# The first modulation group in two column parts of 2 KB rows, with TensorE's four steps kept

## The chip, the cores and the metric

The kernel runs on one core of one Trainium2 chip. The metric is the device time of one execution in microseconds (us); lower is better. Three runs of the kernel before took 1268.62, 1269.05 and 1270.79 us, so the median is 1269.05.

## The reference

The reference is a small diffusion backbone of two layers over 256 latent and 256 context tokens with a model width of 1024. Each layer is a token mixer (a bidirectional state space mixer in layer 0, differential attention in layer 1) followed by a mixture of experts. Every sub-layer works on a normalised and modulated input. Cut to what the change touches:

```
mod_l = (silu(c) @ ada_w[i] + ada_b[i])          # ada_w: (2, 1024, 6144), float32
mod_c = (silu(c_ctx) @ ada_w[i] + ada_b[i])
sh1, sc1, g1, sh2, sc2, g2 = split(mod_l, 6)     # each 1024 wide; the same for mod_c
hl = rmsnorm(xl, norm1_g[i]) * (1 + sc1) + sh1
hc = rmsnorm(xc, norm1_g[i]) * (1 + csc1) + csh1
zxbcdt = hl @ ssd_w_in                           # layer 0: the first use of hl and hc
```

The opening of the kernel needs only `sh1` and `sc1` of layer 0, that is columns 0 to 2047 of `ada_w[0]`: 8 MB of the matrix. All data is float32.

## The kernel before, in words

Five engines run programs of their own and meet on semaphores. Data is kept with the 1024 model columns as 8 blocks (k) of 128 partitions: `hT[:, k, :]` holds block k of all 512 tokens, transposed.

The opening loads x and ctx, normalises them, transposes them to `hT` and modulates `hT` in place. The modulation is computed in four parts (h = 0 to 3). Part h yields shift and scale for the columns h\*256 to h\*256+255, which are the blocks k = 2h and 2h+1 of `hT`. For each part TensorE (`ada_part_tensor`) first puts the bias into a bank of PSUM (`ada_bias_rows`, line 301, 8 matmuls), waits for the part's weights (`wait_full`) and then runs 64 matmuls (line 331: 8 blocks k by 4 column pieces j; j = 0, 1 are the shift, j = 2, 3 the scale). VectorE copies the result (438), TensorE transposes it (432), VectorE turns it into columns (445, 446), and ScalarE (460) and VectorE (462) modulate the two blocks of `hT`. TensorE then uses these two blocks at once: in `fused_tensor` it runs, for each h, the dt projection of the part before (806), the first conv projection for k = 2h, 2h+1 (910), the next part's reduction (`ada_part_tensor(h + 1)`), and the second projection for the same blocks (910) around the next part's transpose. After part 3 the dt values are transposed and the projections go on without a break between them.

The weights of part h come from `ada_first_sync(h)`: two loads of 1 MB on SyncE's queue (line 291), one for the shift columns and one for the scale columns, each of 256 columns, so the rows in memory are 1 KB long. A part fills slot h of `ring` (a slot is 4096 floats in each of 128 partitions). Each load adds 16 to the semaphore `full[h]`; `wait_full(pe, h, 1)` waits for 32.

The order of the work is written out by hand. SyncE issues, in this order: the identity (252), x (255), part 0 (291), the first half of the columns of conv group 0 (`group_weights_sync(0, 0)`, 727, 1 MB, rows of 1 KB), part 1, the dt weights and three small rows (715 to 718), parts 2 and 3, the other half of conv group 0, two constant triangles (249), conv group 1 (162, 2 MB in rows of 2 KB) and then loads that wait for TensorE's progress (from 731 on). ScalarE's queue brings ctx and the small vectors.

Of the kernel before, what the change touches and what calls it, by code (L numbers as in the profile page):

```python
# [22 lines left out]
P = 128  # L23
D = 1024
KD = D // P
TT = 4
T = TT * P
NB = 512
# [68 lines left out]
def backbone(nc, x, c, ctx, c_ctx, ada_w, ada_b, norm1_g, norm2_g,  # L97
# [4 lines left out]
    with es:  # L102
# [3 lines left out]
        def sem(name):  # L106
            return es.enter_context(nc.semaphore(name))
# [21 lines left out]
        def carve(base, at, *shape):  # L129
            n = int(np.prod(shape))  # L130
            v = base[:, at:at + n]
            if len(shape) == 2:
                v = v.rearrange("p (a b) -> p a b", a=shape[0])
            if len(shape) == 3:
                v = v.rearrange("p (a b c) -> p a b c", a=shape[0], b=shape[1])
            return v

        def slot(s, a):
            flat = ring[:, s, :] if s < SLOTS else {SLOTS: arena[:, 4096:8192], SLOTS + 1: hT[:, :, :].rearrange("p k t -> p (k t)"), NINTH: arena[:, 0:4096], SPARE: spare[:, :]}[s]
            return flat.rearrange("p (a b) -> p a b", a=a)  # L140
# [10 lines left out]
        full = [sem(f"slot{s}_full") for s in range(SLOTS + 3)]  # L151
# [33 lines left out]
        def filled(s, fill):  # L185

            return 16 * moe0.end_fills[NINTH] + 48 * fill if s == SPLIT else 16 * fill

        def wait_full(pe, s, fill):

            pe.wait_ge(full[s], filled(s, fill) + (48 if s == SPLIT else 16))
# [12 lines left out]
        def blocks(w, c0, n=NB):  # L204

            return w[:, c0:c0 + n].rearrange("(k p) n -> p k n", p=P)
# [9 lines left out]
        c_sil = carve(Xflat, 0, KD, 32)  # L216
# [30 lines left out]
        def consts_sync(sp):  # L247
            for dst, src in ((tri_up, up_d), (tri_lo, lo_d)):
                sp.dma_start(dst, src).then_inc(consts_in, 16)

        def load_ident(eng):
            eng.dma_start(ident[:, :], id_d).then_inc(x_in[0], 16)

        def load_x(eng, n):
            eng.dma_start(xa[:, 2 * n:2 * n + 2, :], (ctx, x)[n][0].rearrange("(t p) n -> p t n", p=P)).then_inc(x_in[n], 16)
# [32 lines left out]
        def ada_first_sync(sp, h):  # L288

            for v_ in range(2):  # L290
                sp.dma_start(slot(h, 2 * KD)[:, v_ * KD:(v_ + 1) * KD, :], blocks(ada_w[0], v_ * D + h * 2 * P, 2 * P)).then_inc(full[h], 16)

        def ada_part_psum(h, j):

            return psum[32 * j:32 * j + 32, 7, h * P:(h + 1) * P]

        def ada_bias_rows(pe, h):

            for j in range(4):
                c0 = (j // 2) * D + h * 2 * P + (j % 2) * P  # L300
                pe.matmul(ada_part_psum(h, j), ident[0:6, 0:1].broadcast_to([6, 32]), ada_rows[0:6, c0:c0 + P], start=True, stop=False)
# [22 lines left out]
        def ada_part_tensor(pe, h):  # L324

            ada_bias_rows(pe, h)
            wait_full(pe, h, 1)
            for k in range(KD):
                for j in range(4):
                    c0 = (j % 2) * P  # L330
                    m = pe.matmul(ada_part_psum(h, j), c_sil[:, k, :], slot(h, 2 * KD)[:, KD * (j // 2) + k, c0:c0 + P],
                                  start=False, stop=(k == KD - 1))
            m.then_inc(ada_done, 1)

# [379 lines left out]
        def dt_loads(eng):  # L714
            eng.dma_start(w_dt, w_in[:, IN_DT:IN_DT + 64].rearrange("(k p) n -> p k n", p=P)).then_inc(w_dt_in, 16)
            for dst, v in ((dt_bias, ssd_dt_bias), (expA, ssd_a_log)):
                eng.dma_start(dst, row(v[0].rearrange("d h -> (d h)"))).then_inc(w_dt_in, 16)
            eng.dma_start(d_skip, row(ssd_d[0])).then_inc(w_dt_in, 16)

        def group_weights_sync(sp, n, half=None):  # L720

            src = blocks(w_in, 2 * INNER + n * NB)
            if half is None:
                load(sp, 4 + n, src, KD)
            else:
                part = slice(half * 2 * P, (half + 1) * 2 * P)
                sp.dma_start(slot(4 + n, KD)[:, :, part], src[:, :, part]).then_inc(full[4] if half else cw_in[0], 16)
# [525 lines left out]
        def wout_sync(sp):  # L1253
            sp.wait_ge(ada_used, IN_WALK + 1)
            wout_load(sp, 1, 1, 1, off_mm, NT)
            sp.wait_ge(mod_out, 32 * (WALKED - 1))
            sp.dma_start(X[:, 0:2, :], ctx[0].rearrange("(t p) n -> p t n", p=P)).then_inc(x_back, 16)
            sp.wait_ge(v_ready, NT)
            sp.wait_ge(ada_used, IN_WALK + 2)
            for cd in range(2):  # L1260
                sp.dma_start(GB[:, cd, :], mod_row(0, 2, cd)).then_inc(gate_in, 16)
            wout_load(sp, 0, 0, 1, ada_used, IN_WALK + 5)
            sp.wait_ge(y_scale, SUMSQ_MM)
            sp.wait_ge(yT_ready, NT)
            sp.dma_start(X[:, 2:4, :], x[0].rearrange("(t p) n -> p t n", p=P)).then_inc(x_back, 16)
            border_sync(sp, 7)
# [1495 lines left out]
        def att_small_sync(sp):  # L2762

            for dst, src in ((rope.rearrange("p t a d -> p t (a d)"), rope_d.rearrange("(t p) a d -> p t (a d)", p=P)),
                             (gains[:, 0].rearrange("p m d -> p (m d)"), row(da_q_norm[0].rearrange("m d -> (m d)"))),
                             (gains[:, 1].rearrange("p m d -> p (m d)"), row(da_k_norm[0].rearrange("m d -> (m d)"))),
                             (sub_g, da_sub_norm[0].rearrange("(e o) -> e o", o=1)),
                             (lqk[:, 0, :], row(da_lam_q[0].rearrange("m d -> (m d)"))),
                             (lqk[:, 1, :], row(da_lam_k[0].rearrange("m d -> (m d)")))):
                sp.dma_start(dst, src).then_inc(A["small_in"], 16)  # L2770
# [361 lines left out]
        @block.sync  # L3132
        def _(sp):
            load_ident(sp)
            load_x(sp, 1)
            ada_first_sync(sp, 0)
            group_weights_sync(sp, 0, 0)
            ada_first_sync(sp, 1)
            dt_loads(sp)
            ada_first_sync(sp, 2)  # L3140
            ada_first_sync(sp, 3)
            group_weights_sync(sp, 0, 1)
            consts_sync(sp)
            group_weights_sync(sp, 1)
            fused_sync(sp)
            wout_sync(sp)
            moe0.norm.load(sp, lambda e: None)
            moe0.router_load(sp)
            att_small_sync(sp)
            sp.wait_ge(mod_out, 32 * WALKED)  # L3150
            mod_b_sync(sp)
            stored = [(moe0.row_stored[j], 16 * (TT // 2)) for j in range(2)]
            moe0.sync_first(sp, 0, ([(ada_used, PIECES)], [(wo_mm, TT)], [], [(wo_mm, 2 * TT)], [], [(wo_mm, 2 * TT + 1)], []))
            moe0.sync_first(sp, SLOTS + 1, ([moe0.scored()], stored + [(moe0.s["h_T_mm"], 2)]))
            moe0.sync_rest(sp)
            sp.wait_ge(*moe0.used(*moe0.holder[NINTH]))
            sp.wait_ge(*moe0.routed("LAST"))
            moe0.gates_load(sp)
            moe0.sync_more(sp)
            att_sync(sp)  # L3160
            k_used = (A["qkv_mm"], 20)
            moe1.sync_first(sp, 1, ([k_used], [], [], [], []))
            sp.wait_ge(A["o_mm"], LT * DA_H)
            moe1.norm.load(sp, lambda e: None)
            moe1.router_load(sp)
            moe1.sync_first(sp, 9, ([(A["oT_mm"], 2), (A["o_sums"], 4)],))
            moe1.sync_first(sp, 6, ([(A["out_mm"], 3)], [(A["out_mm"], 4)], [(A["out_added"], 4), (norm_s["sumsq"], moe1.norm.at["sumsq"] + LT)]))
            moe1.gates_load(sp)
            moe1.sync_rest(sp)
            moe1.sync_more(sp)  # L3170
            for m, (c0, c1) in enumerate(cols_ for _, cols_ in TAIL_PARTS[1]):
                for t in range(LT):
                    sp.wait_ge(moe1.s["summed"], moe1.at["summed"] + 4 * (moe1.ng - 1) + 2 * m + t + 1)
                    sp.dma_start(out[0, t * P:(t + 1) * P, c0:c1], X[:, 2 + t, c0:c1]).then_inc(out_stored, 16)
            sp.wait_ge(out_stored, 16 * 3 * LT)
# [127 lines left out]
```

## Time and profile before

| What | Value |
|---|---|
| Median of three runs | 1269.05 us (1268.62 to 1270.79) |
| The profiled execution's own time | 1267.69 us |
| Its span, first to last instruction | 1265.9 us |
| TensorE busy | 1221.6 us, 96% |
| VectorE, ScalarE, GpSimd busy | 599.4, 375.4, 240.2 us |
| Mean granted TensorE clock | 0.997 |
| Bytes moved by DMA | 348.00 MB, 275 GB/s on average |

In the rows, PE is TensorE's matmuls, PEld its weight loads, DVE VectorE, ACT ScalarE, POOL GpSimd, SP SyncE (SPq its queue of transfers). A row of the timeline gives start, duration, engine, line, operation, result<-operands, shape and count, and in brackets the idle time before it with what ended it. A row of the stretches gives start:end, length, the busy time of each engine shown with its count of instructions, the granted TensorE clock (1.00 is full), the share of time for which the 16 DMA engines were busy, and GB/s. A row of the waits gives who waited for whom: us in total, times, longest. A row of the DMA issues gives the transfer, KB each and us from issue to landing. A row of the queues gives packets, MB and the share of 16 engines.

### The profile page before, as it was taken

What the parts mean: (1) busy time and instruction counts of PE and PEld (TensorE: products, weight loads), DVE (VectorE), ACT (ScalarE), POOL (GpSimd) and SP (SyncE); (2) the same over time, 40 slices, a digit from 0 to 9 for tenths busy, and PEclk for the clock granted to TensorE, in tenths of its full rate; (3) what the DMA queues carried; (4) which work ended last, traced back from release to release, by engine and by line L of the source; (5) the groups of instructions that cost most, each with busy time, mean ns of one, the idle gap of its engine ahead of it and who ended that gap; (6) DMA issues with size and microseconds to landing.
All of it is one profiled execution on the core that took longest, in us unless ns stands there. A gap on an engine that the chain in (4) does not pass through costs nothing. (4 is left out here: it accounts for less than half of the span.)

```text
span 1265.9 us, 15175 instructions
## 1 busy us (share of the span) xinstructions
PE 1221.6 (96%) x6031; PEld 584.6 (46%) x6031; DVE 599.4 (47%) x920; ACT 375.4 (30%) x709; POOL 240.2 (19%) x192
## 2 busy tenths in 40 slices
PE   5999999999999999999999999899999899999997
PEld 4444454554555444573333333444445555444423
DVE  2457476676786323461111111857667655232223
ACT  3335667666687001111100100320116521000000
POOL 1002355546556300000000001220200300000000
PEclk9999999999999999999999999999999999999999
DMA  9544544565316963389999999976248346999997
GB/s 307 180 138 150 199 158 143 206 211 181 130 61 252 355 246 149 154 329 426 425 428 427 427 428 417 392 289 221 78 178 345 128 180 255 426 425 428 425 423 276
DMA packets 87312, 348.00 MB, mean 275 GB/s; under 512 B 9697, under 2 KB 40849, under 8 KB 70465
## 3 DMA queue, kind: packets, MB, share of 16 engines
q1 hardware_dynamic: 81984, 328.92, 66.8%
q10 hardware_dynamic: 2743, 9.11, 1.8%
q0 software_dynamic: 2512, 8.97, 1.8%
q8 instruction: 49, 0.80, 0.3%
q14 instruction: 24, 0.20, 0.0%
HBM read 337.81 MB, written 9.17 MB: 274 GB/s over the span
## 5 line engine op out<-in xcount | busy, mean ns | idle before, releaser
L1933 PE MATMUL psum<-ring,arena 128*32 128x512 f32 (+2 forms) x1280 | 311.8, 596 | 1.7 <-DVE arena L2264 1.6
L910 PE MATMUL psum<-hT,ring 128*128 128x512 f32 x384 | 171.7, 598 | 1.7 <-ACT hT L460 1.7
L1933 PEld LDWEIGHTS psum<-ring,arena 128*32 128x32 f32 (+2 forms) x1280 | 95.4, 126 | 157.6 <-issue 153.6
L2870 PE MATMUL psum<-ring,hT 128*128 128x512 f32 x320 | 139.4, 593 | 1.0 <-ACT hT L2628 1.0
L1278 PE MATMUL psum<-ring 128*128 128x512 f32 x256 | 114.1, 602 | 0.8 <-issue 0.8
L922 PE MATMUL psum<-hT,ring 128*128 128x512 f32 x256 | 112.5, 592 | 0.0
L910 PEld LDWEIGHTS psum<-hT,ring 128*128 128x128 f32 x384 | 70.6, 190 | 86.2 <-issue 84.6
L2870 PEld LDWEIGHTS psum<-ring,hT 128*128 128x128 f32 x320 | 59.9, 190 | 74.1 <-issue 72.5
L1134 DVE SCALAR_TENSOR_TENSOR arena<-arena,X 128x512 f32<-128x512 f32 x96 | 87.9, 916 | 3.4
L1933 PE MATMUL psum<-arena 128*64 128x512 f32 (+1 forms) x256 | 88.4, 594 | 0.0
L1933 PE MATMUL psum<-spare,arena 128*64 128x512 f32 (+1 forms) x192 | 84.8, 594 | 0.0
L2200 ACT ACTIVATE arena<-psum 128x512 f32<-128x512 f32 x17 | 18.1, 1068 | 203.8 <-PE psum L1933 203.8
L1072 ACT ACTIVATE ring<-ring,dts 128x128 f32<-128x128 f32 x256 | 76.5, 388 | 0.5
L1278 PEld LDWEIGHTS psum<-ring 128*128 128x128 f32 x256 | 48.3, 192 | 60.9 <-issue 59.7
L922 PEld LDWEIGHTS psum<-hT,ring 128*128 128x128 f32 x256 | 47.4, 190 | 53.6 <-issue 53.6
L2249 DVE TENSOR_TENSOR arena<-arena,psum 128x512 f32<-128x512 f32 x17 | 18.1, 1065 | 107.6 <-PE psum L1933 107.6
L1230 POOL TENSOR_TENSOR arena<-arena 128x512 f32<-128x512 f32 x15 | 43.3, 2888 | 80.0 <-DVE arena L1181 80.0
L1933 PE MATMUL psum<-hT,arena 128*32 128x512 f32 (+2 forms) x160 | 56.4, 594 | 0.1
L2955 ACT ACTIVATE arena<-psum 128x512 f32<-128x512 f32 x20 | 11.9, 597 | 114.3 <-PE psum L2870 114.3
L1220 POOL TENSOR_TENSOR arena<-arena,dts 128x512 f32<-128x512 f32 x32 | 37.6, 1195 | 32.2 <-ACT arena L1054 32.2
L1211 POOL TENSOR_TENSOR ring<-ring,arena 128x512 f32<-128x512 f32 x16 | 20.4, 1273 | 117.1 <-ACT ring L1065 115.0
L548 ACT ACTIVATE arena<-X 128x1024 f32<-128x1024 f32 x10 | 10.6, 1059 | 102.4 <-DVE X L1343 82.6
(383 smaller groups left out, 1705.5 us busy)
## 6 DMA issues: line engine op xcount, KB each, us to landing
ring<-in_moe_w_up SPq DMA_DIRECT2D x20, 2048.0 KB, 17.7
ring<-in_moe_w_down SPq DMA_DIRECT2D x19, 2048.0 KB, 21.0
ring<-in_moe_w_gate SPq DMA_DIRECT2D x18, 2048.0 KB, 13.8
ring<-in_ssd_w_in SPq DMA_DIRECT2D x18, 1024.0 KB, 8.0
ring<-acs_d SPq DMA_DIRECT2D x16, 1024.0 KB, 4.8
spare<-in_ada_w SPq DMA_DIRECT2D x16, 1024.0 KB, 5.0
arena<-in_ada_w SPq DMA_DIRECT2D x27, 512.0 KB, 5.6
ring<-in_da_w_in SPq DMA_DIRECT2D x6, 2048.0 KB, 15.9
```

The source lines that it names most:

```text
L910: mm = pe.matmul(psum[:, bank, :], w_[:, k, c0:c0 + P], hT[:, k, :], start=(k == 0), stop=(k == KD - 1))
L922: mm = pe.matmul(psum[:, 1, :], zw[b % 2][:, k, (i % 2) * P:(i % 2 + 1) * P], hT[:, k, :], start=(k == 0), stop=(k == KD - 1))
L1072: m = act.activation(x_, x_, ACT.Relu, scale=-1.0, bias=ebias[:, b:b + 1])
L1134: ins = v.scalar_tensor_tensor(out=o, in0=u_[:, :, tap:tap + SEG], scalar=cols[:, t_:t_ + 1], in1=o, op0=ALU.mult, op1=ALU.add)
L1211: pool.tensor_tensor(out=ec[:, 0:2], in0=ec[:, 0:2], in1=c4[:, 0:2].broadcast_to([P, 2, 2, P]), op=ALU.mult).then_inc(ec_ready, 1)
L1220: pool.tensor_tensor(out=XW[:, :, n, :].rearrange("p c (h e) -> p c h e", h=2), in0=xtok[:, i % 2].rearrange("p c (h e) -> p c h e", h=2), ...
L1230: step(pool.tensor_tensor(out=ysq, in0=z_, in1=z_, op=ALU.mult))
L1278: mm = pe.matmul(psum[:, wout_bank(n), :], yT[:, k, t * P:(t + 1) * P], slot((4 + k // KD, k // KD)[half], KD)[:, k % KD, :], start=(k == ...
L1933: mm = pe.matmul(psum[rows, dst, :], lhsT[:, k, rows], weight(s_, a, k, part), start=(k == 0), stop=(k == a - 1))
L2200: act.activation(by_down(u[:, n % 2, :]), as_made(psum[:, 2, :]), ACT.Silu).then_inc(s["silu"], 1)
L2249: v.tensor_tensor(out=by_down(u[:, j, :]), in0=by_down(u[:, j, :]), in1=as_made(psum[:, 3, :]), op=ALU.mult).then_inc(s["u_ready"], 1)
L2870: mm = pe.matmul(psum[:, 4 + m_ % 2, :], hT[:, k, t * P:(t + 1) * P], slot(qkv_slot[n], KD)[:, k, :], start=(at_k == 0), stop=(at_k == KD ...
```

## The change

`ada_first_sync(h)` is now called for h = 0 and h = 2 only. A call loads the columns of two parts: 512 columns of the shift into slot h and 512 columns of the scale into slot h + 1, each as two loads of 1 MB (four blocks k each), with rows of 2 KB. The order on SyncE's queue becomes: x, group one (4 MB), half of conv group 0, the dt weights, group two (4 MB), the other half, the constants, conv group 1. TensorE keeps its four parts; each now waits for both slots of its pair and picks its 256 columns out of the 512.

```diff
         def ada_first_sync(sp, h):
             for v_ in range(2):
-                sp.dma_start(slot(h, 2 * KD)[:, v_ * KD:(v_ + 1) * KD, :], blocks(ada_w[0], v_ * D + h * 2 * P, 2 * P)).then_inc(full[h], 16)
+                src = blocks(ada_w[0], v_ * D + h * 2 * P, NB)
+                for k0 in (0, KD // 2):
+                    sp.dma_start(slot(h + v_, KD)[:, k0:k0 + KD // 2, :], src[:, k0:k0 + KD // 2, :]).then_inc(full[h + v_], 16)
 ...
         def ada_part_tensor(pe, h):
             ada_bias_rows(pe, h)
-            wait_full(pe, h, 1)
+            pair = h - h % 2
+            for v_ in range(2):
+                wait_full(pe, pair + v_, 1)
             for k in range(KD):
                 for j in range(4):
-                    c0 = (j % 2) * P
-                    m = pe.matmul(ada_part_psum(h, j), c_sil[:, k, :], slot(h, 2 * KD)[:, KD * (j // 2) + k, c0:c0 + P],
+                    c0 = (h % 2) * 2 * P + (j % 2) * P
+                    m = pe.matmul(ada_part_psum(h, j), c_sil[:, k, :], slot(pair + j // 2, KD)[:, k, c0:c0 + P],
                                   start=False, stop=(k == KD - 1))
 ...
             ada_first_sync(sp, 0)
             group_weights_sync(sp, 0, 0)
-            ada_first_sync(sp, 1)
             dt_loads(sp)
             ada_first_sync(sp, 2)
-            ada_first_sync(sp, 3)
             group_weights_sync(sp, 0, 1)
```

## Rows read from the trace of the kernel before

**Rows 1.** Stretches, TensorE alone: busy us (instructions), clock, DMA share, GB/s.

```profile
60.00:110.00 50.00, 48.56 (x164) 1.00 0.50 172
```

**Rows 2.** Waits of SyncE's queue, 0 to 80 us.

```profile
SPq L731 <- PE psum L910: 28.3, 1, 28.3
```

**Rows 3.** Timeline of the opening, parts 0 and 1.

```profile
18.31 0.42 PE L301 MATMUL psum<-arena,ident 6*32 6x128 f32 x8
18.66 1.69 PEld L331 LDWEIGHTS psum<-ring,X 128*32 128x32 f32 x64 [0.20 <-issue]
...
23.11 1.95 PE L910 MATMUL psum<-hT,ring 128*128 128x512 f32 x4 [1.75 <-ACT hT L460]
...
25.73 1.95 PE L331 MATMUL psum<-ring,X 128*32 128x128 f32 x64 [0.32 <-DMA ring<-in_ada_w]
```

**Rows 4.** Timeline of the opening, parts 2 and 3.

```profile
33.88 1.95 PE L331 MATMUL psum<-ring,X 128*32 128x128 f32 x64 [0.89 <-DMA ring<-in_ada_w]
...
40.72 0.42 PE L301 MATMUL psum<-arena,ident 6*32 6x128 f32 x8
...
41.16 1.95 PE L331 MATMUL psum<-ring,X 128*32 128x128 f32 x64
```

**Rows 5.** Waits of TensorE over the whole span.

```profile
PE psum L331 <- DMA ring<-in_ada_w: 1.2, 2, 0.9
```

**Rows 6.** Timeline of SyncE's queue: four of its issues.

```profile
2.32 2.96 SPq L291 DMA_DIRECT2D ring<-in_ada_w  x1
5.33 4.25 SPq L727 DMA_DIRECT2D ring<-in_ssd_w_in  x1
...
23.61 2.22 SPq L291 DMA_DIRECT2D ring<-in_ada_w  x1
...
27.97 2.83 SPq L291 DMA_DIRECT2D ring<-in_ada_w  x1
```

**Rows 7.** DMA issues to landing, of the four issues of rows 6, in their order.

```profile
ring<-in_ada_w SPq DMA_DIRECT2D x1, 1024.0 KB, 13.8
ring<-in_ssd_w_in SPq DMA_DIRECT2D x1, 1024.0 KB, 13.8
ring<-in_ada_w SPq DMA_DIRECT2D x1, 1024.0 KB, 10.2
ring<-in_ada_w SPq DMA_DIRECT2D x1, 1024.0 KB, 13.1
```

**Rows 8.** Stretches, all engines; the last column is GB/s.

```profile
11.00:21.00 10.00, 8.32 (x100) 7.06 (x98) 4.79 (x9) 3.68 (x10) 2.24 (x4) 1.00 1.10 348
44.00:46.00 2.00, 2.00 (x10) 0.58 (x9) 1.06 (x4) 1.27 (x3) 0.00 (x0) 1.00 1.07 388
5.00:8.00 3.00, 0.00 (x0) 0.00 (x0) 0.00 (x0) 2.96 (x5) 0.31 (x2) 1.00 1.03 399
640.00:720.00 80.00, 80.00 (x439) 30.14 (x434) 10.61 (x14) 8.16 (x12) 2.81 (x3) 1.00 1.01 428
```

**Rows 9.** Queue q1 in 11 to 21, 43 to 47 and 640 to 720 us.

```profile
q1 hardware_dynamic: 3459, 3.48, 110.1%
...
q1 hardware_dynamic: 752, 1.48, 100.7%
...
q1 hardware_dynamic: 2103, 30.52, 89.6%
```

**Rows 10.** One shape at two places (min/median/max ns), and three stretches of TensorE.

```profile
L503 PE MATMUL psum<-ident,arena x32: 378/421/476, 9.3 to 18.0; 128*128 128x128 f32 x32
...
L614 PE MATMUL psum<-ident,X x8: 272/273/328, 541.3 to 542.1; 128*128 128x128 f32 x8
...
779.60:783.00 3.40, 1.67 (x9) 0.97 0.96 398
783.00:786.40 3.40, 3.29 (x9) 0.53 1.04 396
1247.20:1250.60 3.40, 1.69 (x16) 1.00 1.08 360
```

## The prediction, made before the changed kernel was run

> **What bounds the kernel now.** I read four views. The stretches of TensorE first: from 60 to 110 us, right behind the opening, it is busy for 48.56 of 50 us [rows 1]. What the opening hands over late is therefore not caught up by TensorE there. SyncE's own waits next: behind the opening its queue stands 28.3 us until TensorE has finished a projection (L731) [rows 2], so the later loads are released by TensorE's progress and move with it. A shift of the opening goes to the end almost one for one.
>
> So what sets the opening? The timeline shows one chain, passed four times: bias matmuls (L301), the reduction of one modulation part (L331, 64 matmuls, 1.95 us), a copy, a transpose, the modulation of hT by ScalarE and VectorE, then matmuls on the columns just modulated (L910) [rows 3]. Part 0 starts its reduction at 18.66, part 1 at 25.73, part 2 at 33.88, part 3 at 41.16 [rows 3, 4]. How much of this is waiting for weights, the waits view says: 1.2 us in all, in two waits, the longest 0.9 [rows 5]; that one stands ahead of part 2 [rows 4], the other 0.32 us ahead of part 1 [rows 3]. Part 2 would thus be ready at 33.88 - 0.89 = 32.99. Part 0 does not wait: its second megabyte, issued at 2.32, lands 13.8 us later, at 16.1 [rows 6, 7]. **The opening is paced by TensorE's chain; faster loads can win at most 1.2 us.**
>
> **The change part by part.** *Rate.* The modulation loads so far have rows of 1 KB, and the stretch 11 to 21 us, in which nearly all packets are of that size, moves 348 GB/s: 1.049 MB / 0.348 = 3.01 us for a part of 1 MB. The nearest row for 2 KB is 44 to 46 us, where the conv weights of group 1 come in with 512 columns out of a wide matrix, as the new loads do: 388 GB/s, or 2.70 us per MB [rows 8]. That its packets are 2 KB and the others 1 KB shows in the counts: 1.48 MB in 752 against 3.48 MB in 3459 [rows 9]. Bounds: no gain, 3.01; above, the 4 KB rows of x and ctx with 399 GB/s, 2.63. The 428 GB/s of the expert weights [rows 8] would be 2.45, but those packets average 30.52 MB / 2103, over 14 KB [rows 9]. I take 2.70.
>
> *First group.* In place of 2 MB (part 0 alone) the queue now carries 4 MB (parts 0 and 1) before part 0 may start, since it waits for both slots of its pair. What lay ahead of these loads is unchanged. The landing moves by 4 x 2.70 - 2 x 3.01 = +4.8 us, from 16.1 to 20.9. The cover was 18.66 - 16.1 = 2.6 us; it is gone, and part 0 starts about 2.2 us late. With 2.63 or 3.01 per MB it would be 1.9 or 3.5 us.
>
> *Part 1* finds its weights there: its wait of 0.32 goes, and it starts 1.9 us late instead of 2.2.
>
> *Loads between the groups.* The first conv weights (L727, one half, 1 KB rows) now stand behind four modulation megabytes instead of two: they were issued at 5.33 and landed 13.8 us later, at 19.1 [rows 6, 7], and move to 23.9. Their reader, the L910 at 23.11 [rows 3], moves to 25.3, so 1.4 us of cover remain; cost nothing. The dt weights keep five megabytes ahead of them (four of modulation and one of conv, before and after), four of which are now faster: earlier, cost nothing. The second conv half, the constants and the next group likewise keep the same bytes ahead of them.
>
> *Second group.* This is what is late next. Part 2's last megabyte was issued at 23.61 and landed 10.2 us later, at 33.8, just ahead of the 33.88 at which TensorE went on [rows 4, 6, 7]. Ahead of that landing stood six modulation megabytes and one of conv weights behind x. Now part 2 needs both halves of the second group, so eight modulation megabytes and one of conv weights: 8 x 2.70 + 3.01 - 7 x 3.01 = +3.5 us, hence 37.4. The dt loads' time is in both. Part 2 would be ready at 32.99 + 1.9 = 34.9, so TensorE waits 2.5 us, and starts 3.5 us later than before. Bounds: at 2.63 per MB +3.0, at 3.01 per MB +6.0. There is also a straggler: the last load of part 3 landed 13.1 us after its issue at 27.97, at 41.1 [rows 6, 7], 7.3 us behind part 2's last though it is 2 MB or 6.0 us; such a lag of 1.2 us may fall on the second group, which would make +4.7.
>
> *Part 3* has its weights with part 2 and follows 7.28 us behind it (33.88 to 41.16), at 44.7. Before, its weights landed at 41.1 and TensorE's bias matmuls ended at 40.72 + 0.42 = 41.14 [rows 4], so no wait is saved there.
>
> *Instructions.* SyncE issues eight loads of 1 MB as before, in two runs of four. It is far ahead of the data (issue 5.33, landing 19.1), so an issue's place costs nothing; if that lead were gone, an issue takes up to 4.25 us [rows 6]. TensorE tests two semaphores per part instead of one, four tests more: between nothing and the 0.2 us of issue idle ahead of L331 [rows 3] each; they are passed while it waits anyway in parts 0 and 2, so at most 0.4, taken as nothing. Matmul count, shapes and tiles in PSUM stay.
>
> **Sum:** +3.5 us, all of it from part 2's start. The profiled execution (1267.69, span 1265.9) would become 1271.2. It lies 1.36 below the median of 1269.05; on the median the forecast is 1272.55, said as 1272.6. About 0.2%, 2.5 us, is what a measurement of this kernel can tell from no change.
>
> For loads into SBUF the trace shows 348, 388, 399 and 428 GB/s [rows 8]. The Trainium skill, page "DMA: Bandwidth & Descriptors", section "Bandwidth", states that loads from HBM are bound at some 358 GB/s per core; by that rule the 2 KB rows would gain next to nothing and the sum would be about +5.4 us (an estimate from that page's figure). Three of the four rows lie above the limit and disagree with it.
>
> **The rivals.**
> *(a) The transfer rate hardly rises*, or the change doesn't do what it says because the 2 KB rows go out as smaller packets. At 3.01 us per MB part 2 moves by 8 x 3.01 + 3.01 - 21.07 = +6.0, 1275.1. For it: the modulation matrix has only ever been seen at 348. Against it: the row of 388 with packets of 2 KB. The limit of that page of the Trainium skill, "DMA: Bandwidth & Descriptors", would make this case.
>
> *(b) The loads are faster than the row I took*, and the change is not slower. It decides at part 2: at 428 GB/s, 8 x 2.45 + 3.01 - 21.07 = +1.5, 1270.6; below +2.5 from 2.57 us per MB on, 407 GB/s; break-even would be at 2.26 us, 464 GB/s, which no row reaches. For it: the modulation loads have the whole queue. Against: at 399 even rows of 4 KB stay under 407. So this ends within 0.2% and hardly ever faster.
>
> *(c) TensorE's clock falls in the new waits.* TensorE would be idle from 18.7 to 20.9 and from 34.9 to 37.4. The transposes ahead of 18.4 have a median of 421 ns against 273 for the same shape at 541 us [rows 10]: the engine starts at the lower level (1.2 GHz), whatever the clock column prints there. Later the granted clock is at the lower level from 783.0 to 786.4 (0.53 on average), behind a stretch with 1.67 of 3.40 us busy; behind 1247.2 it stays up with 1.69 of 3.40 [rows 10], and matmuls kept their speed over the opening's own gap of 1.75 us ahead of L910 [rows 3]. So it is open. Price: a reduction and a projection at the lower level, 1.95 + 1.95 us more [rows 3], of which the 2.5 us of waiting for part 2 hide all but 1.4: +4.9, 1274.0; with one more reduction, +6.9. It decides once it loses over 2.5 us. The Trainium skill, page "TensorE: Matmul & The Clock Gate", section "HAM oscillation — how this bites in real kernels", says that waits for loads between short bursts of matmuls bring the engine back to the lower clock; the fall at 783 agrees with that, the row at 1247 does not.
>
> *(d) The delay is taken up later*: some load after the opening is late anyhow. SyncE's 28.3 us of standing speak against it. It would end near 1269 to 1271.
>
> **How the numbers follow.** Forecast (+2.6 to +4.7): 0.55. Clock: 0.20. Faster loads: 0.13. Rate hardly rises: 0.07. Taken up later: 0.05. Slower by over 0.2%: 0.55 + 0.20 + 0.07 = 0.82, less 0.07 for cases close to the bound: 0.75; faster 0.03; the same 0.22. The range goes from 1270.4 (the 428 GB/s of (b)) to 1275.4, which holds (a) and the nearer half of (c).
>
> **What would show it.** First L331 at about 20.9, marked as waiting for the modulation load, and no wait at the second; the third at about 37.4 with 2.5 us of idle time; the fourth 7.28 us on with none; 385 to 390 GB/s while the groups come in; the work behind 50 us unchanged but 3.5 us later. Wrong if the first L331 starts before 20, if the groups move at over 400 or under 365 GB/s, if L910 waits for conv weights, or if a single L331 or L910 run takes clearly more than 1.95 us (the clock).

## The result, and the profile after

The changed kernel takes 1272.5 us (median) against 1268.4 for the kernel before in the same comparison: a ratio of 1.0029 with a 95% interval of 1.0022 to 1.0037. It is slower by 2.8 to 4.7 us; +3.5 was forecast. One of the twelve executions of the changed kernel took 1608.14 us at a mean granted clock of 0.75 (0.99 to 1.00 in the others), and the ratio leaves it out. The profiled execution took 1272.3 us, with a span of 1270.6.

The timeline of TensorE in the changed kernel, whose lines answer to [rows 3] and [rows 4] (line 331 of before is now 335, 910 is 914, 301 is 303):

```profile
16.86 0.42 PE L303 MATMUL psum<-arena,ident 6*32 6x128 f32 x8
20.85 3.31 PE L335 MATMUL psum<-ring,X 128*32 128x128 f32 x64 [3.57 <-DMA ring<-in_ada_w]
...
26.65 3.31 PE L914 MATMUL psum<-hT,ring 128*128 128x512 f32 x4 [1.75 <-ACT hT L464]
29.89 0.65 PE L303 MATMUL psum<-arena,ident 6*32 6x128 f32 x8
30.48 1.95 PE L335 MATMUL psum<-ring,X 128*32 128x128 f32 x64
...
37.31 0.42 PE L303 MATMUL psum<-arena,ident 6*32 6x128 f32 x8
37.66 1.96 PE L335 MATMUL psum<-ring,X 128*32 128x128 f32 x64
...
44.84 1.96 PE L335 MATMUL psum<-ring,X 128*32 128x128 f32 x64
```

Part 0 starts at 20.85, as forecast (20.9), and waits for the modulation load. Part 2 starts at 37.66 (37.4 was forecast) and part 3 at 44.84 (44.7). But the way between is another one. Part 0's reduction takes 3.31 us in place of 1.95, the first projection too, and the bias matmuls of part 1 0.65 in place of 0.42: 1.36 + 1.36 + 0.23 = 2.95 us more. And part 2 does not wait at all: its reduction follows 0.35 us behind the start of its bias matmuls (37.31 to 37.66), as part 0's does in the kernel before, where nothing is waited for (18.31 to 18.66 [rows 3]). The waits of TensorE for modulation weights, against two of 1.2 us in all in [rows 5], are now a single one:

```profile
PE psum L335 <- DMA ring<-in_ada_w: 3.6, 1, 3.6
```

Why the matmuls are slow, the stretches show (TensorE's busy time and its count, granted clock, DMA share, GB/s). The granted clock is at the lower level of 1.2 GHz behind the wait, comes back and falls a second time while the first projection runs. The first row is for the rate: in 10 to 16 us nearly everything moved belongs to the first group, 387 GB/s against 388 in the row of 2 KB in [rows 8].

```profile
10.00:16.00 6.00, 4.54 (x25) 1.00 1.05 387
...
20.85:24.20 3.35, 3.31 (x64) 0.58 1.17 294
24.20:27.20 3.00, 0.88 (x3) 0.98 0.96 315
27.30:30.70 3.40, 3.40 (x20) 0.53 1.06 401
30.70:34.00 3.30, 3.30 (x69) 1.00 1.05 387
```

Where the data were meanwhile: three issues of SyncE's queue, the last megabyte of the first group, the first conv half and the last megabyte of the second group,

```profile
5.45 2.61 SPq L293 DMA_DIRECT2D ring<-in_ada_w  x1
8.10 3.33 SPq L731 DMA_DIRECT2D ring<-in_ssd_w_in  x1
...
23.94 0.95 SPq L293 DMA_DIRECT2D ring<-in_ada_w  x1
```

and the time from each to its landing, in the same order (view of the DMA issues):

```profile
ring<-in_ada_w SPq DMA_DIRECT2D x1, 1024.0 KB, 15.3
ring<-in_ssd_w_in SPq DMA_DIRECT2D x1, 1024.0 KB, 15.7
...
ring<-in_ada_w SPq DMA_DIRECT2D x1, 1024.0 KB, 13.6
```

So the first group is there at 5.45 + 15.3 = 20.75, the conv half at 23.8, the second group at 23.94 + 13.6 = 37.54 (20.9, 23.9 and 37.4 were forecast). TensorE's chain is ready for part 2 at 37.66. **Two limits meet within 0.2 us: the slowed chain of TensorE and the landing of the second group.** With the profile of the changed kernel alone one would blame the clock; whether the loads would have held part 2 at the same place is what the runs below were made for. The lag of 1.2 us that the prediction allowed for a straggler did not appear: the four loads of the second group land 2.7 to 2.8 us apart.

Part 3 starts 44.84 - 41.16 = 3.68 us later than before. Much later, the matmuls of line 922 (926 after) stand at

```profile
403.28 7.03 PE L922 MATMUL psum<-hT,ring 128*128 128x512 f32 x16
```

in the timeline before and at

```profile
406.97 7.03 PE L926 MATMUL psum<-hT,ring 128*128 128x512 f32 x16
```

after: 3.69 us. So far the shift goes through whole, as forecast. At the second router, near 1030 us, it is 3.47 us, and the spans differ by 4.7 us. Of the last 1.2 us, 0.8 come in between 1040 and 1170 us, where this execution of the changed kernel at first has a lower granted clock (the first row is the kernel before, the second the changed one):

```profile
1040.00:1060.00 20.00, 19.15 (x145) 1.00 0.64 254
1040.00:1060.00 20.00, 19.46 (x145) 0.91 0.68 263
```

This is not the work of the change: two kernels with the modulation loads of before have the lower clock there too (0.83 from 1040 to 1050 us; "dt rows later" and "before, gap filled" in the table below). The other 0.4 us are not explained.

### The profile page after: what moved, and what is told of

The parts are those of the page before. It is cut to its first block and busy times, and to the rows that moved or that the text cites. A ratio compares the mean times of both kernels' runs of the same rounds, so it can differ in the third digit from the quotient of the medians.

```text
span 1270.6 us, 15179 instructions
## 1 busy us (share of the span) xinstructions
PE 1222.9 (96%) x6031; PEld 586.3 (46%) x6031; DVE 600.4 (47%) x920; ACT 375.4 (30%) x709; POOL 240.0 (19%) x192
## 5 line engine op out<-in xcount | busy, mean ns | idle before, releaser
L914 PE MATMUL psum<-hT,ring 128*128 128x512 f32 x384 | 173.1, 602 | 1.7 <-ACT hT L464 1.7
L914 PEld LDWEIGHTS psum<-hT,ring 128*128 128x128 f32 x384 | 70.9, 191 | 86.5 <-issue 84.9
L2959 ACT ACTIVATE arena<-psum 128x512 f32<-128x512 f32 x20 | 11.9, 597 | 114.3 <-PE psum L2874 114.3
L1224 POOL TENSOR_TENSOR arena<-arena,dts 128x512 f32<-128x512 f32 x32 | 37.5, 1193 | 33.1 <-ACT arena L1058 33.1
```

The source lines that it names most:

```text
L914: mm = pe.matmul(psum[:, bank, :], w_[:, k, c0:c0 + P], hT[:, k, :], start=(k == 0), stop=(k == KD - 1))
L1224: pool.tensor_tensor(out=XW[:, :, n, :].rearrange("p c (h e) -> p c h e", h=2), in0=xtok[:, i % 2].rearrange("p c (h e) -> p c h e", h=2), ...
```

## Experiments

The theories. **Loads**: part 2 starts when the second group lands. **Clock**: part 2 starts when the chain, slowed by the lower clock, gets there. **Both**: two limits at the same place, so that removing one of them gains nothing.

The marks of all profiled executions (start of each part's reduction, us) and the ratio of each kernel to the kernel before. One execution of each kernel was profiled, and the marks are of that one; the ratio is from all its executions.

| Kernel | part 0 | part 1 | part 2 | part 3 | ratio (95%) |
|---|---|---|---|---|---|
| before | 18.66 | 25.73 | 33.88 | 41.16 | |
| changed | 20.85 | 30.48 | 37.66 | 44.84 | 1.0029 (1.0022 to 1.0037) |
| 24 fillers | 22.99 | 31.32 | 38.50 | 45.68 | 1.0030 (1.0019 to 1.0042) |
| second group apart | 20.95 | 30.89 | 38.07 | 45.26 | 1.0041 (1.0028 to 1.0054) |
| both, 24 fillers | 24.02 | 30.70 | 37.89 | 45.07 | 1.0024 (1.0014 to 1.0034) |
| 12 fillers | 21.30 | 27.98 | 37.43 | 46.24 | 1.0021 (1.0011 to 1.0031) |
| both, 12 fillers | 21.67 | 28.35 | 35.53 | 42.72 | 1.0010 (1.0000 to 1.0020) |
| 1 KB rows, paired | 22.32 | 32.86 | 41.08 | 48.26 | 1.0055 (1.0040 to 1.0069) |
| first group apart | 18.84 | 25.79 | 39.01 | 47.87 | 1.0053 (1.0039 to 1.0067) |
| dt rows later | 17.44 | 26.07 | 34.88 | 42.07 | 0.9993 (0.9984 to 1.0002) |
| before, gap filled | 16.82 | 25.78 | 34.58 | 41.76 | 1.0003 (0.9994 to 1.0012) |
| dt rows later, gap filled | 18.44 | 25.83 | 33.01 | 40.19 | 0.9990 (0.9981 to 0.9999) |

### Fillers in the first wait, 24 and 12

```diff
             ada_bias_rows(pe, h)
+            if h == 0:
+                keep_busy(pe, 6, 24)
             pair = h - h % 2
```

`keep_busy` is a helper of the kernel: matmuls of the identity with itself into a bank that is free at that moment. The second run has 12 in place of 24.

> TensorE is given 24 filler matmuls (128x128, results not used) between part 0's bias matmuls and its wait for the first group, so that its clock does not fall. Loads theory (part 2 waits for the second group, the clock loss lies under that wait): first reduction still at about 20.9 but 1.95 us long in place of 3.31, first L910 run 1.95 in place of 3.31; part 2 ready at about 34.9, waits to about 37.5; time within 1 us of the changed kernel's 1272.5. Clock theory (the slowed chain alone sets part 2): part 2 starts at about 34.9 and the time falls by 2.8 us to about 1269.7.

The timeline of the run with 24:

```profile
17.44 5.62 PE L315 MATMUL psum<-ident 128*128 128x128 f32 x48
22.99 1.95 PE L337 MATMUL psum<-ring,X 128*32 128x128 f32 x64
...
27.44 3.60 PE L916 MATMUL psum<-hT,ring 128*128 128x512 f32 x4 [1.75 <-ACT hT L466]
```

A miss: 24 fillers are 48 instructions and take 5.62 us, so they themselves held part 0 until 22.99, and the clock fell at the first projection all the same. It tells nothing between the theories.

> As the run with 24 fillers, with 12 of them (2.8 us at the rate of that run, where 24 took 5.6 and delayed part 0 themselves): they should end at about 20.3, ahead of the first group. Two coinciding limits: first reduction at about 20.9 in 1.95 us, no slow L910, part 2 ready at 34.9 but waiting for the second group to about 37.5; part 3 7.2 us later at 44.7, unless the clock falls in that wait; time 1271.5 to 1273, as the changed kernel. Clock alone: part 2 starts at 34.9 without a wait, time about 1269.6.

```profile
18.43 2.94 PE L315 MATMUL psum<-ident 128*128 128x128 f32 x24
21.30 1.95 PE L337 MATMUL psum<-ring,X 128*32 128x128 f32 x64
...
25.75 1.96 PE L916 MATMUL psum<-hT,ring 128*128 128x512 f32 x4 [1.75 <-ACT hT L466]
...
37.43 3.00 PE L337 MATMUL psum<-ring,X 128*32 128x128 f32 x64 [2.19 <-DMA ring<-in_ada_w]
40.36 1.71 PE L916 MATMUL psum<-hT,ring 128*128 128x512 f32 x2
...
46.24 1.96 PE L337 MATMUL psum<-ring,X 128*32 128x128 f32 x64
```

This is the execution as the prediction described it, but for 0.4 us by which the fillers hold part 0 back (21.30 against 20.9): reduction and projection in 1.95 and 1.96 us, part 2 ready early, and then a wait of 2.19 us for the second group, to 37.43. Clock alone is refuted: without the loss part 2 starts no earlier than 37.4. Moreover the clock then falls in this second wait (3.00 and 1.71 us in place of 1.95 and 1.12), so part 3 is even later than in the changed kernel. The time is that of the changed kernel within the intervals.

### The second group apart: the late landing removed

Parts 2 and 3 are loaded and read as before the change (two loads of 1 KB rows each); the first group stays as changed.

```diff
-            ada_first_sync(sp, 2)
+            ada_single_sync(sp, 2)
+            ada_single_sync(sp, 3)
```

> The first group as in the changed kernel; parts 2 and 3 loaded apart with 1 KB rows as before, so that part 2's weights land 10.8 - 6.0 = 4.8 us earlier, at about 32.8. Loads theory alone: part 2 starts when TensorE's chain is ready, at 34.9, and the time falls by some 2.7 us to about 1269.8. Clock theory alone: the chain is slowed as in the changed kernel, part 2 at about 37.7, time unchanged near 1272.5. Both limits at the same place: also unchanged, and only the next run falls.

```profile
20.95 3.64 PE L342 MATMUL psum<-ring,X 128*32 128x128 f32 x64 [3.51 <-DMA ring<-in_ada_w]
...
27.23 3.38 PE L921 MATMUL psum<-hT,ring 128*128 128x512 f32 x4 [1.75 <-ACT hT L471]
...
38.07 1.95 PE L342 MATMUL psum<-ring,X 128*32 128x128 f32 x64
```

Part 2's second load is issued at 22.34 us, and the view of the DMA issues gives its time to landing:

```profile
ring<-in_ada_w SPq DMA_DIRECT2D x1, 1024.0 KB, 10.8
```

So its weights are there at 33.1 (32.8 expected), 5 us ahead of their use. The loads alone are refuted too: part 2 no longer waits for anything, and still starts at 38.07, because the reduction and the projection took 3.64 and 3.38 us. The time does not fall (1.0041 against 1.0029, with intervals that overlap).

### Both removed

The same kernel with fillers ahead of part 0's wait, first 24, then 12.

> Both at once: parts 2 and 3 loaded apart as in the run before, and 24 filler matmuls ahead of part 0's wait. If the late second group and the fallen clock are two limits that coincide, this run alone gains: part 2 at about 34.9 (32.99 of the kernel before + 2.2 late start of part 0 - 0.3), part 3 at about 42.2, time about 1 us over the kernel before, 1269.4. If the loads alone or the clock alone set it, it gains nothing over whichever of the two runs removed that one.

```profile
18.46 5.63 PE L320 MATMUL psum<-ident 128*128 128x128 f32 x48
24.02 1.95 PE L344 MATMUL psum<-ring,X 128*32 128x128 f32 x64
```

Again the 24 fillers are the limit: from 24.02 on the chain runs at full speed (part 2 13.87 us later, at 37.89) but starts too late.

> Parts 2 and 3 apart with 1 KB rows, and 12 fillers ahead of part 0's wait: both limits gone. First reduction at about 20.9, part 2 at about 34.9, part 3 at about 42.2; 1.0 us behind the kernel before at part 3, so 1269.4 or some 2.7 us under the changed kernel. If either limit alone explained the delay, one of the runs with that limit alone removed would be as fast as this one.

```profile
21.67 1.95 PE L344 MATMUL psum<-ring,X 128*32 128x128 f32 x64
...
26.11 1.96 PE L923 MATMUL psum<-hT,ring 128*128 128x512 f32 x4 [1.75 <-ACT hT L473]
...
35.53 1.95 PE L344 MATMUL psum<-ring,X 128*32 128x128 f32 x64
```

With both limits gone part 2 starts at 35.53 (34.9 was expected; the fillers began late here and held part 0 until 21.67, 0.8 us behind the changed kernel) and part 3 at 42.72, and the ratio falls to 1.0010, whose interval ends below that of the changed kernel. What is left, 1.56 us at part 3, is the first group's late landing and the delay by the fillers. By time alone this run is hardly told from the one with 12 fillers and the second group (medians 1269.8 and 1271.9 us, intervals of the ratios that overlap); the marks tell them apart, with part 2 at 35.53 without a wait against 37.43 behind one of 2.19 us. **Both limits are real, each holds part 2 at about the same place in the profiled executions, and in the changed kernel they coincide.**

### The row length alone

The order and the waits of the change, but each slot is filled by two loads of 256 columns.

```diff
-                for k0 in (0, KD // 2):
-                    sp.dma_start(slot(h + v_, KD)[:, k0:k0 + KD // 2, :], src[:, k0:k0 + KD // 2, :]).then_inc(full[h + v_], 16)
+                for c0 in (0, 2 * P):
+                    sp.dma_start(slot(h + v_, KD)[:, :, c0:c0 + 2 * P], src[:, :, c0:c0 + 2 * P]).then_inc(full[h + v_], 16)
```

> The order and the waits of the changed kernel, but the rows stay 1 KB (each slot filled by two loads of 256 columns). It prices the row length alone. At 3.01 us per MB in place of 2.70: the first group 1.24 us later, first reduction at about 22.1; the second group 2.48 us later, landing at about 40.0. Loads theory: part 2 at 40.0, time about 2.4 us over the changed kernel, 1274.9. Clock theory: part 2 follows the first reduction by the same 16.8 us, 38.9, time about 1273.7.

```profile
22.32 3.64 PE L335 MATMUL psum<-ring,X 128*32 128x128 f32 x64 [3.83 <-DMA ring<-in_ada_w]
...
28.59 3.75 PE L914 MATMUL psum<-hT,ring 128*128 128x512 f32 x4 [1.75 <-ACT hT L464]
...
32.86 2.82 PE L335 MATMUL psum<-ring,X 128*32 128x128 f32 x64
...
40.55 0.42 PE L303 MATMUL psum<-arena,ident 6*32 6x128 f32 x8
41.08 1.96 PE L335 MATMUL psum<-ring,X 128*32 128x128 f32 x64
```

Part 0 starts 22.32 - 20.85 = 1.47 us later (1.24 expected) and part 3 48.26 - 44.84 = 3.42 us later (table); the median is 1274.8 against 1272.5, and the intervals of the two ratios do not meet. So the longer rows do what they are for: without them the pairing costs some 2.3 us more. It is the pairing that loses. Neither theory's mark for part 2 was met (40.0 and 38.9 expected, 41.08 measured), because both limits moved further than expected: the second group's last load, issued at 28.99, lands 11.9 us later, at 40.9, and the chain, in which part 1's reduction is slow as well (2.82 us), is ready at 40.55 + 0.35 = 40.9. Again the two meet.

### The first group apart: the other half alone

Parts 0 and 1 as before the change, parts 2 and 3 as one group with 2 KB rows.

```diff
-            ada_first_sync(sp, 0)
+            ada_single_sync(sp, 0)
             group_weights_sync(sp, 0, 0)
+            ada_single_sync(sp, 1)
```

> The other half of the change alone: parts 0 and 1 apart with 1 KB rows as before, parts 2 and 3 as one group with 2 KB rows. Part 0 at 18.7 and part 1 at 25.7 as in the kernel before, no clock loss up to there. The second group lands 4 x 2.70 - 2 x 3.01 = 4.8 us after 33.8, at 38.6; TensorE, ready at 33.0, waits 5.6 us. Loads: part 2 at 38.6, part 3 at 45.9, time +4.8 us, 1273.1. With the clock falling in that wait a reduction and two projections more slowly, part 3 up to 3 us later still, up to 1276.

```profile
25.79 1.96 PE L342 MATMUL psum<-ring,X 128*32 128x128 f32 x64 [0.20 <-DMA ring<-in_ada_w]
...
39.01 3.64 PE L342 MATMUL psum<-ring,X 128*32 128x128 f32 x64 [5.96 <-DMA ring<-in_ada_w]
```

Up to part 1 it is the kernel before. Part 2 waits 5.96 us to 39.01 (38.6 by the loads) and, behind that wait, its reduction takes 3.64 us: part 3 stands 47.87 - 41.16 = 6.7 us behind the kernel before. Half the change costs more than the whole (ratio 1.0053), 47.87 - 44.84 = 3.03 us at part 3. Of these, 39.01 - 37.66 = 1.35 us are the later landing without the first group's 2 KB rows, and 3.64 - 1.96 = 1.68 us are part 2's slow reduction, which nothing hides here.

### Can the opening be made faster than before?

The waits of [rows 5] bound what faster loads can win at 1.2 us. One run moves the three dt rows (lines 717 and 718), which are first needed at 47 us, behind part 3, with a semaphore count of their own:

```diff
             ada_first_sync(sp, 3)
+            dt_rows(sp)
```

> The kernel before with the three small dt rows (line 717, 718) issued behind part 3 instead of ahead of part 2; only the dt weights stay there. Part 2's megabytes should land some 1 us earlier and its wait of 0.89 us go: part 2 at 33.0, time 0.9 us under the kernel before (0.07%), hardly more than can be measured. If ScalarE's or VectorE's dt work then waits for the rows (first use at 47 us) nothing is won.

```profile
26.07 2.82 PE L331 MATMUL psum<-ring,X 128*32 128x128 f32 x64 [1.88 <-DMA ring<-in_ada_w]
...
34.88 1.95 PE L331 MATMUL psum<-ring,X 128*32 128x128 f32 x64
```

Part 2's wait is gone, but this execution came to part 1 early, waited 1.88 us, and there the matmuls became slow. The ratio says no difference. The next two runs put 6 fillers into the gap of 1.75 us ahead of the first projection [rows 3], alone and with the moved rows:

```diff
             first_mod_tensor(pe, 0)
+            for n in range(2):
+                pe.wait_ge(hmod[n], TT)
+            keep_busy(pe, 3, 6)
             for h in range(PARTS):
```

> The kernel before with 6 filler matmuls (1.4 us at the rate measured for fillers) in TensorE's gap of 1.75 us between part 0's transpose and its first projection. If the clock falls in that gap in some executions of the kernel before too, its slower executions go: median some 0.5 to 1 us below the kernel before (0.04 to 0.08%). If it falls there hardly ever, no difference; the opening's marks (reductions at 18.7, 25.7, 33.9, 41.2) stay.

```profile
25.78 3.57 PE L331 MATMUL psum<-ring,X 128*32 128x128 f32 x64 [2.21 <-DMA ring<-in_ada_w]
```

No gain: the gap is filled, but the wait ahead of part 1 (2.21 us in this execution) is not, and part 1's reduction is slow in spite of the fillers.

> The three dt rows issued behind part 3, and the same 6 fillers in the gap of 1.75 us. In the profile of the run with the rows alone the clock fell ahead of part 1 (reduction of 2.82 us) and gave back what the earlier landing had won. With the clock held: part 2 ready and its weights there at about 33.0, part 3 at about 40.3, time 0.9 us or more below the kernel before, about 1267.5. If the clock falls elsewhere in the opening, equal to the kernel before.

```profile
20.97 1.51 PE L313 MATMUL psum<-ident 128*128 128x128 f32 x12
...
25.83 1.96 PE L331 MATMUL psum<-ring,X 128*32 128x128 f32 x64 [0.63 <-DMA ring<-in_ada_w]
...
33.01 1.95 PE L331 MATMUL psum<-ring,X 128*32 128x128 f32 x64
...
40.19 1.96 PE L331 MATMUL psum<-ring,X 128*32 128x128 f32 x64
```

This version has the lowest median: part 2 starts at 33.01 without a wait, as expected, part 3 at 40.19, 0.97 us ahead of the kernel before; the median is 1267.7 against 1268.6, the ratio 0.9990 (0.9981 to 0.9999). It is faster than the changed kernel; against the kernel before its margin is just clear of zero, and with eleven kernels compared that may be chance. How much of it is the fillers' is not shown: this execution came to part 1 late and waited 0.63 us only, so its clock may have stayed up without them.

## Why the prediction was right, and which step failed

**What bounds the opening** held. TensorE's chain paces it, and what it hands over late is not made up: 3.68 us at part 3, 3.69 at 403 us, 3.47 at 1030 us.

**The rate** held: 387 GB/s for the first group against the 388 taken from another matrix. The rival of an unchanged rate (a) is refuted by that and by the run with 1 KB rows, the faster one (b) too. The Trainium skill, page "DMA: Bandwidth & Descriptors", section "Bandwidth", has loads from HBM bound at some 358 GB/s per core; the modulation loads went over it as well.

**The first group** held: landing at 20.75 (20.9), part 0 at 20.85. The cover of 2.6 us was overrun by 2.2 as computed from part 0's start before. TensorE's wait was longer, 3.57 us, since this execution came to part 0 earlier (bias matmuls at 16.86 against 18.31).

**The loads between the groups** held: the conv half landed at 23.8 (23.9), and the wait of 1.75 us ahead of L914 was for ScalarE, not for weights.

**The second group**: its landing held (37.54 against 37.4), and with it the sum. The step that failed is the one after it: "Part 2 would be ready at 32.99 + 1.9 = 34.9, so TensorE waits 2.5 us". In the profiled execution TensorE was ready at 37.66 and waited for nothing, since 2.95 us had gone to the lower clock. One of the prediction's own signs of being wrong came true with it: a run of L331 or L910 (now L335 and L914) that takes clearly more than 1.95 us. The 2.5 us of waiting did appear as soon as the clock was kept up (2.19 us with 12 fillers).

**Rival (c)**, the clock, was thus not a rival but a companion: given a chance of 0.20, it came true in the profiled execution. Its price was put too high: 3.9 us, of which 1.4 would show; measured were 2.95, of which at most 0.2 show, because the second group's landing stood behind it as a floor. That the number came out right is in part luck: the slowed chain happened to end where the forecast wait would have ended. With a faster second group the clock would have made the same time, as the run with the second group apart shows (part 2 at 38.07). The absolute time, 1272.5 against 1272.6, is luck in part as well: it was built on a median of 1269.05 from three runs, where twelve give 1268.4, so that the medians differ by 4.1 us and not by 3.5.

**Part 3** follows part 2 by 7.18 us (7.28 forecast), without a wait. **Rival (d)**, a delay taken up later, is refuted by the 3.69 and 3.47 us; SyncE's queue indeed just stands longer, 35.0 us in place of 28.3 [rows 2].

**A slip in the range**: its lower end, 1270.4, is said to be (b)'s time at 428 GB/s, which the same text works out as 1270.6.

## What to carry to other kernels

Where loads are brought forward in larger groups, count the bytes ahead of the first use and of each later one, and compare each landing with the moment its reader is ready without it: longer rows at 387 in place of 348 GB/s could not pay for 2 MB more ahead of the first step. In these runs a wait of 1.9 us or more in front of short bursts of matmuls cost twice, once as idle time and once as slower matmuls behind it. Two limits that end at the same moment hide each other, so try removing each alone and then both.

## What the runs showed that was not expected

**Every longer wait for a modulation load was followed by slow matmuls, no short one was.** In the profiled executions above, waits of 0.20, 0.32, 0.63 and 0.89 us were followed by reductions of 1.95 or 1.96 us; waits of 1.88, 2.19, 2.21, 3.51, 3.57, 3.83 and 5.96 us by reductions of 2.82, 3.00, 3.57, 3.64, 3.31, 3.64 and 3.64 us. I had left this open, with rows for either answer. The Trainium skill, page "TensorE: Matmul & The Clock Gate", section "HAM oscillation — how this bites in real kernels", says that waits for loads between short bursts bring the lower clock back; these runs agree with it. Nor is a wait for loads needed: in the run with 24 fillers the first projection took 3.60 us behind nothing but the usual gap of 1.75 us. With the same fillers and the second group apart it took 1.95 us behind the same gap; what makes the difference is not shown. The fall at 783 us in the kernel before [rows 10], which the prediction set beside waits for loads, stands behind two idle times of 0.94 and 0.79 us that VectorE ended, of which this is the second:

```profile
782.29 8.11 PE L1933 MATMUL psum<-ring,arena 128*64 128x512 f32 x26 [0.79 <-DVE arena L2264]
```

**The opening's pace differs from one execution to the next.** TensorE came to part 0's bias matmuls at 18.31 us in the profile before and at 16.86 in that after, though no work of TensorE ahead of them was changed. The last 16 transposes ahead of them are slow in the one, and fast in the other, in two groups of eight:

```profile
14.75 3.63 PE L503 MATMUL psum<-ident,arena 128*128 128x128 f32 x16 [1.29 <-DVE arena L488]
...
14.58 1.10 PE L507 MATMUL psum<-ident,arena 128*128 128x128 f32 x8 [1.30 <-DVE arena L492]
15.84 1.09 PE L507 MATMUL psum<-ident,arena 128*128 128x128 f32 x8 [0.16 <-DVE arena L492]
```

In the runs without fillers ahead of it, part 0's own reduction began anywhere from 16.82 to 18.84 when it did not wait. An execution that gets there early waits longer for part 1 (1.88 and 2.21 us at starts of 17.44 and 16.82, against 0.32 and 0.20 at 18.66 and 18.84) and loses the time again at the lower clock.

**The clock also falls far behind the opening, in some executions only.** In the profile before it is 0.83 on average from 530 to 540 us and from 780 to 790 us, in that of the changed kernel from 530 to 540 us only, and in that of the run with 24 fillers it is 1.00 in both. That run is 4.53 us behind the kernel before at 403 us and only 2.1 us at the end. So a difference of 1 or 2 us between the whole times of two single executions says little of an edit in the opening; its marks in the timeline, and medians of many executions, say more.
